# First slice in two halves of blocks, the first pair reordered, decays moved to VectorE, and low-rank matmuls in array quarters

### What is the reference?

```python
h = rms_norm(x, norm_pre)
qA, fA, iA, gA, qB, kB, vB, gB, aB, zA, zB = split(h @ w_in)
forget = lb + (1 - lb) * sigmoid(fA);  log_f = log(forget)
o_a = gated_linear_attention(silu(qA) * DK_A**-0.5, 1 - forget, iA, log_f)
o_a = head_rms_norm(o_a, head_norm_a) * silu(gA)
log_alpha = log_sigmoid(aB @ w_gla_up + b_gla) / 16      # rank 16
o_b = gated_linear_attention(qB * DK_B**-0.5, kB, vB, log_alpha)
o_b = head_rms_norm(o_b, head_norm_b) * silu(gB)
y = sigmoid(zA) * (o_a @ w_branch_a) + sigmoid(zB) * (o_b @ w_branch_b)
x = x + rms_norm(y @ w_out, norm_post)
out = x + sigmoid(x @ w_ple_gate) * rms_norm(p @ w_ple, norm_ple)
# attention:  S_t = diag(exp(log_g_t)) S_{t-1} + k_t v_t^T ;  o_t = S_t^T q_t
```

### Which lines change?

- The first slice's blocks 0 and 1 are projected, logged, scanned and centred ahead of blocks 2 and 3, whose q and f come next; the gate projections g follow the sums of squares of slice 1. Two scans stand ahead of slice 1's norm on VectorE, two behind it. Half of slice 1's squares move from VectorE to ScalarE.
- The loads of WAg move behind the second chunk of slice 1 in GpSimd's queue; the two masks are loaded ahead of slice 1.
- In the first pair VectorE gates the output, takes the state and masks the second tile's scores ahead of the pair's scans, ScalarE squares the output earlier, and TensorE's sums of squares of slice 2 come later.
- `centre` and `q_decayed` move from GpSimd to VectorE in all slices.
- The low-rank projection, 8 matmuls into 16 columns, is padded to 32 columns, and its 8 steps go to the four quarters of the array's columns in turn, two for each; the second matmul, with `wup` repeated four times, adds the quarters up over 128 rows.

```diff
     wA_d = din("w_A", [128, 16384])
-    wB_d = din("w_B", [128, 12416])
+    wB_d = din("w_B", [128, 12544])
     wz_d = din("w_z", [128, 16384])
     wab_d = din("w_ab", [128, 8, 1024])
     wout_d = din("w_out", [128, 8192])
     wple_d = din("w_ple", [128, 2048])
     wg_d = din("w_g", [128, 8192])
-    wup_d = din("w_up", [16, 256])
+    wup_d = din("w_up", [128, 256])
     vecs_d = din("vecs", [128, 26])
...
         WBg = at("WBg", BY + 16384, [4, 8, 128], BF16)
-        WBa = at("WBa", BY + 24576, [8, 16], BF16)
         Wza = at("Wza", BX, [8, 8, 128], BF16)
...
         sm_lbl, gpre, hna, hnb, bgl = vecs[:, 0:8], vecs[:, 8:16], vecs[:, 16:20], vecs[:, 20:24], vecs[:, 24:26]
+
+        WBa = at("WBa", so, [8, 32], BF16)
         sty = [small["sty0"], small["sty1"]]
...
                 sp.dma_start(out=xT[0][:, 2 * c:2 * c + 2, :], in_=xT_d[0, :, 2 * c:2 * c + 2, :]).then_inc(d_x[0][c], 16)
+            sp.wait_ge(d_wq[0], 16)
+            sp.dma_start(out=mask01, in_=mask01_d).then_inc(d_m01, 16)
+            sp.dma_start(out=maskc, in_=maskc_d).then_inc(d_mc, 16)
...
                                  in_=xT_d[s, :, 2 * c:2 * c + 2, :]).then_inc(d_x[s][c], 16)
-                if s == 1:
-                    sp.dma_start(out=mask01, in_=mask01_d).then_inc(d_m01, 16)
-                    sp.dma_start(out=maskc, in_=maskc_d).then_inc(d_mc, 16)
...
                                in_=wA_d[:, 4096 + 2048 * h:4096 + 2048 * (h + 1)]).then_inc(d_wf[h], 16)
-                pool.dma_start(out=WAg[:, 2 * h:2 * h + 2].rearrange("p a b c -> p (a b c)"),
-                               in_=wA_d[:, 8192 + 2048 * h:8192 + 2048 * (h + 1)]).then_inc(d_wgt[h], 16)
-            pool.dma_start(out=wup[0:16, :], in_=wup_d).then_inc(d_wup, 16)
-
-            def centre(j, e):
-
-                pool.wait_ge(v_sc, j + 1)
-                c4 = cE[e].rearrange("p (t i) -> p t i", t=4)
-                pool.tensor_tensor(out=lf[e].rearrange("p (t i) -> p t i", t=4), in0=c4,
-                                   in1=c4[:, :, 63:64].to_broadcast([128, 4, 128]), op=ALU.subtract).then_inc(g_d, 1)
-
-            def q_decayed(j, s, b, e):
-                pool.wait_ge(a_E, j + 1)
-                if s >= 2:
-                    pool.wait_ge(p_o, 4 * (s - 1))
-                if s < 4:
-                    pool.tensor_tensor(out=qT[s % 2][:, b, :], in0=qs[e], in1=cE[e], op=ALU.mult).then_inc(g_qT, 1)
-                else:
-                    pool.wait_ge(g_qz, min(s - 3, 2))
-                    pool.tensor_tensor(out=qT[s % 2][0:64, 2 * b, :], in0=qs[e][0:64, :], in1=cE[e][0:64, :],
-                                       op=ALU.mult).then_inc(g_qh, 1)
-
-                    pool.wait_ge(g_qh, j - 15)
-                    pool.tensor_tensor(out=qT[s % 2][64:128, 2 * b + 1, :], in0=qs[e][64:128, :],
-                                       in1=cE[e][64:128, :], op=ALU.mult).then_inc(g_qT, 1)
-                    pool.wait_ge(g_qT, j + 1)
+            pool.dma_start(out=wup, in_=wup_d).then_inc(d_wup, 16)
...
             pool.wait_ge(d_x[1][1], 16)
+            for h in range(2):
+                pool.dma_start(out=WAg[:, 2 * h:2 * h + 2].rearrange("p a b c -> p (a b c)"),
+                               in_=wA_d[:, 8192 + 2048 * h:8192 + 2048 * (h + 1)]).then_inc(d_wgt[h], 16)
             pool.dma_start(out=WAv.rearrange("p a b -> p (a b)"), in_=wA_d[:, 12288:16384]).then_inc(d_wv, 16)
-            for j in range(4):
-                centre(j, (j + 2) % 4)
-            for j in range(4):
-                q_decayed(j, 0, j, (j + 2) % 4)
             for p in range(0, 14):
...
                     pool.wait_ge(v_hT, 32)
-                    pool.dma_start(out=WBa.rearrange("p a b -> p (a b)"), in_=wB_d[:, 12288:12416]).then_inc(d_wba, 16)
+                    pool.dma_start(out=WBa.rearrange("p a b -> p (a b)"), in_=wB_d[:, 12288:12544]).then_inc(d_wba, 16)
                     pool.dma_start(out=WBqk.rearrange("p a b c -> p (a b c)"), in_=wB_d[:, 4096:8192]).then_inc(d_wbqk, 16)
...
                 state_in(G0)
-                if hh < 8:
-                    centre(j0, 0)
-                    centre(j0 + 1, 1)
-                    state_in(G1)
-                    q_decayed(j0, s, 2 * i, 0)
-                    q_decayed(j0 + 1, s, 2 * i + 1, 1)
-                else:
-                    centre(j0, 0)
-                    state_in(G1)
-                    q_decayed(j0, s, i, 0)
+                state_in(G1)
                 if p >= 1:
...
                     act.wait_ge(p_z, 2 * (s - 4))
-                act.activation(out=aT[0:16, :], in_=bankf(bank)[0:16, :], func=AF.Copy).then_inc(a_aT, 1)
+                act.activation(out=aT, in_=bankf(bank), func=AF.Copy).then_inc(a_aT, 1)
             def q_k_B(j, bq, bk):
                 act.wait_ge(p_q, j + 1)
-                act.wait_ge(g_qT, j)
+                act.wait_ge(v_qT, j)
                 act.activation(out=qs[0], in_=bankf(bq), func=AF.Copy).then_inc(a_q, 1)
...
+
             q_gate(0, 2, 0)
             q_gate(1, 3, 1)
             f_gate(0, 2, 2)
             f_gate(1, 3, 3)
-            out_gate(0, 5)
-            out_gate(1, 6)
-            q_gate(2, 0, 0)
-            q_gate(3, 1, 1)
-            f_gate(2, 0, 2)
-            f_gate(3, 1, 3)
+            log_A(0, 2, 0)
+            log_A(1, 3, 1)
+            x_squares(1, range(0, 2))
+            q_gate(2, 0, 5)
+            q_gate(3, 1, 6)
+            x_squares(1, range(2, 4))
+            f_gate(2, 0, 0)
+            f_gate(3, 1, 1)
             x_log(1)
             x_rstd(1)
-            for j in range(4):
-                log_A(j, (j + 2) % 4, j)
-            for j in range(4):
-                decays_A(j, (j + 2) % 4, j)
+            log_A(2, 0, 2)
+            log_A(3, 1, 3)
+            decays_A(0, 2, 0)
+            decays_A(1, 3, 1)
+            out_gate(0, 2)
+            out_gate(1, 3)
+            out_gate(2, 5)
+            out_gate(3, 6)
+            decays_A(2, 0, 2)
+            decays_A(3, 1, 3)
             tile_decays(0)
...
                     gates_A(j0, 0, bk[0], bk[1], xs)
+                    gates_A(j0 + 1, 1, bk[2], bk[0], xs)
                     if p == 0:
-                        out_gate(2, 5)
-                        out_gate(3, 6)
-                    gates_A(j0 + 1, 1, bk[2], bk[0], xs)
+                        o_squares(G0)
                     log_A(j0, 0, 2 * i)
...
                     decays_B(j0)
-                o_squares(G0)
+                if p >= 1:
+                    o_squares(G0)
                 if i == 1:
...
                     if j >= 4:
-                        dve.wait_ge(g_qT, j - 1)
-                else:
-                    dve.wait_ge(g_qT, j)
+                        dve.wait_ge(v_qT, j - 1)
+                else:
+                    dve.wait_ge(v_qT, j)
                 dve.tensor_tensor_scan(out=cE[e], data0=mask01, data1=lf[e], initial=0.0, op0=ALU.mult,
                                        op1=ALU.add).then_inc(v_sc, 1)
+
+            def centre(j, e):
+
+                dve.wait_ge(v_sc, j + 1)
+                c4 = cE[e].rearrange("p (t i) -> p t i", t=4)
+                dve.tensor_tensor(out=lf[e].rearrange("p (t i) -> p t i", t=4), in0=c4,
+                                  in1=c4[:, :, 63:64].to_broadcast([128, 4, 128]), op=ALU.subtract).then_inc(v_d, 1)
+
+            def q_decayed(j, s, b, e):
+                dve.wait_ge(a_E, j + 1)
+                if s >= 2:
+                    dve.wait_ge(p_o, 4 * (s - 1))
+                if s < 4:
+                    dve.tensor_tensor(out=qT[s % 2][:, b, :], in0=qs[e], in1=cE[e], op=ALU.mult).then_inc(v_qT, 1)
+                else:
+                    dve.wait_ge(g_qz, min(s - 3, 2))
+                    dve.tensor_tensor(out=qT[s % 2][0:64, 2 * b, :], in0=qs[e][0:64, :], in1=cE[e][0:64, :], op=ALU.mult)
+                    dve.tensor_tensor(out=qT[s % 2][64:128, 2 * b + 1, :], in0=qs[e][64:128, :],
+                                      in1=cE[e][64:128, :], op=ALU.mult).then_inc(v_qT, 1)
...
             h_norm(0)
-            for k in range(8):
+            def block_scan(j, s, b, e):
+                scan(j, e)
+                centre(j, e)
+                ends(j, s, b, e)
+
+            def block_decayed(j, s, b, e):
+                q_decayed(j, s, b, e)
+                k_decayed(j, s, b, e)
+
+            dve.wait_ge(d_m01, 16)
+            dve.wait_ge(d_mc, 16)
+            dve.wait_ge(v_s0, 1)
+            block_scan(0, 0, 0, 2)
+            for k in range(4, 8):
                 if k % 2 == 0:
                     dve.wait_ge(d_x[1][k // 2], 16)
                 dve.tensor_tensor(out=hT[1][:, k, :], in0=xT[1][:, k, :], in1=xT[1][:, k, :],
                                   op=ALU.mult).then_inc(v_xsq, 1)
+            block_scan(1, 0, 1, 3)
             h_norm(1)
-            dve.wait_ge(d_m01, 16)
-            dve.wait_ge(d_mc, 16)
-            dve.wait_ge(v_s0, 1)
```

(111 more changed lines are left out.)

### What does the profiler show before the change?

The page is one execution under the profiler, slowest core; times in us unless marked ns, Lnnn a source line. Parts: engine busy times, 40 slices in busy tenths (PEclk is TensorE's granted clock), DMA queues, the critical chain, the costliest instruction groups (busy, mean ns, idle before and its releaser), DMA issues.

```text
span 642.9 us, 11022 instructions; the slowest of 8 cores (638.5 to 642.9 us)
## 1 busy us (share of the span) xinstructions
PE 577.1 (90%) x3040; PEld 267.8 (42%) x3100; DVE 354.8 (55%) x589; ACT 362.7 (56%) x601; POOL 252.1 (39%) x240
## 2 busy tenths in 40 slices
PE   2857778897879999999999998999999999999896
PEld 0313334443434444444444443444444444444443
DVE  0339587796865756565633333435454444545476
ACT  5334878765675878777744254444444445444464
POOL 3004246346634577575543143332332334242200
PEclk9978779998898999999999999999999999999999
DMA  6997010003800049520083083111211021121033
GB/s 164 149 233 255 9 43 25 1 1 50 149 1 2 2 65 167 164 66 2 2 126 71 35 156 87 51 67 67 83 65 67 25 59 67 67 99 66 1 115 116
DMA packets 13050, 48.84 MB, mean 76 GB/s; under 512 B 1840, under 2 KB 1984, under 8 KB 11456
## 3 DMA queue, kind: packets, MB, share of 16 engines
q0 software_dynamic: 3632, 17.38, 16.8%
q1 hardware_dynamic: 9360, 30.75, 14.2%
HBM read 57.11 MB, written 8.39 MB: 102 GB/s over the span
## 4 chain that ended last, share of the span: by engine, by line
PE 65%; DVE 11%; DMA 8%; issue 7%; ACT 5%; POOL 2%; DVEq 1%; SPq 0%; ACTq 0%; POOLq 0%
PE bank L1090 45%; PE bank L1121 13%; DVE cE L846 3%; DMA xC<-x 3%; DMA xT<-xT 3%; DMA WAq<-w_A 2%; DVE hT L810 2%; PE bank L1178 1%; DVE Gst L893 1%; ACT hT L490 1%; PE bank L1322 1%; PE bank L1138 1%; PE bank L1164 1%; PE bank L1184 1%; DVE tg L1046 1%
## 5 line engine op out<-in xcount | busy, mean ns | idle before, releaser
L373 POOL TENSOR_TENSOR ypT<-ta,tb 128x512 bf16<-128x512 f32 x32 | 40.6, 1268 | 85.9 <-DVE tb L975 85.9
L308 POOL TENSOR_TENSOR lf<-cE 128x512 f32<-128x512 f32 x24 | 25.1, 1046 | 105.0 <-DVE cE L846 105.0
L972 DVE TENSOR_TENSOR ta<-ta,bank 128x512 f32<-128x512 f32 x32 | 22.0, 687 | 72.4 <-PE bank L1090 67.5
L1090 PE MATMUL bank<-hT,Wzb 128*128 128x512 bf16 x251 | 60.2, 379 | 0.3
L1090 PE MATMUL bank<-hT,Wza 128*128 128x512 bf16 x251 | 59.9, 379 | 0.5 <-issue 0.3
L1090 PE MATMUL bank<-Wout,ypT 128*128 128x512 bf16 x251 | 57.6, 379 | 1.9 <-POOL ypT L373 1.6
L1090 PE MATMUL bank<-Wg,x1T 128*128 128x512 bf16 x247 | 57.1, 379 | 1.2 <-ACT x1T L752 0.7
L456 POOL TENSOR_TENSOR sty<-sty,nhalf 128x1 f32<-128x1 f32 x16 | 8.8, 550 | 88.1 <-DVE sty L1005 88.1
L870 DVE COPY kt<-bank 128x512 bf16<-128x512 bf16 (+1 forms) x31 | 10.9, 353 | 51.6 <-PE bank L1149 51.6
L1090 PEld LDWEIGHTS bank<-Wout,ypT 128*128 128x128 bf16 x256 | 24.8, 98 | 31.6 <-issue 2.4
L713 ACT ACTIVATE junk_y<-bank 128x512 bf16<-128x512 f32 x32 | 19.1, 597 | 33.4 <-PE bank L1090 33.0
(11 more groups left out here) (150 smaller groups left out, 1264.3 us busy)
## 6 DMA issues: line engine op xcount, KB each, us to landing
xT<-xT SPq DMA_DIRECT2D x16, 512.0 KB, 9.3
xC<-x SPq DMA_DIRECT2D x16, 512.0 KB, 4.0
out<-yo SPq DMA_DIRECT2D x12, 512.0 KB, 2.9
stage<-w_ab SPq DMA_DIRECT2D x8, 512.0 KB, 4.4
Wza<-w_z POOLq DMA_DIRECT2D x2, 1024.0 KB, 17.7
Wzb<-w_z POOLq DMA_DIRECT2D x2, 1024.0 KB, 24.1
Wout<-w_out POOLq DMA_DIRECT2D x2, 1024.0 KB, 14.2
Wg<-w_g POOLq DMA_DIRECT2D x2, 1024.0 KB, 18.9
```

What stands on the lines that cost most here:

```text
L308: pool.tensor_tensor(out=lf[e].rearrange("p (t i) -> p t i", t=4), in0=c4, in1=c4[:, :, 63:64].to_broadcast([128, 4, 128]), op=ALU.subtrac ...
L373: pool.tensor_tensor(out=ypT[s % 2][:, fb, :], in0=ta[n % 2], in1=tb[n % 2], op=ALU.add).then_inc(g_yp, 1)
L972: dve.tensor_tensor(out=ta[n % 2], in0=ta[n % 2], in1=bankf(unit_bank(n, 2)), op=ALU.mult).then_inc(v_ya, 1)
L1090: ins = pe.matmul(out, lhsT=l, rhs=r, start=(i == 0), stop=(i == n - 1))
```

### How long did it take before?

| | |
|---|---|
| median of 3 runs | 646.02 us (644.59 to 646.52) |
| the profiled execution | 644.49 us, span of its slowest core 642.9 us |
| busy in the span | PE 577.1 us, ScalarE 362.7, VectorE 354.8, GpSimd 252.1 |
| GpSimd, centring of a block | 24 of 128x512, mean 1046 ns |

### Faster or slower?

The kernel now needs 2.8% less time.

The changed kernel took 627.8 us (625.96 to 628.6, 4 runs) against 645.31 us for the kernel before on the same chip: a ratio of 0.9723, 95% interval 0.9705 to 0.9741, or about 18 us less. The profiled execution's slowest core spans 626.5 us. Runs in which a die ran at a lower clock are left out everywhere; of the kernel with only WAg's loads put back this leaves two, without an interval.

What follows compares the result with a forecast made beforehand. Bounds differ by stage: a serial chain delays the first transposes, VectorE is full from 120 to 150 us, TensorE nearly always busy behind 220. Terms 11 + 1 + 2 + 4 = 18 us, 646 to 628; predicted 629, range 618 to 640.

Steps and rivals of the forecast that it cites:

- the start: Ahead of the first transposes of kT: two scans and slice 1's norm earlier bring them from 68.86 to about 58 us, 11 us.
- the first pair: First pair of tiles: it loses a wait of 4 us for the squares of its output, counted as 1 us.
- the decays: VectorE's pairs in branch A: four added operations at about 0.67 us, offset by undisturbed copies and kT blocks; 2 us gained.
- the quarters: Low-rank matmuls, 9.2 us busy: if array quarters overlap, two rounds replace eight; 4 us, all on the path.
- The start's two parts: Before the first transposes: WAg's loads leaving the queue bring slice 1's norm 4 us earlier; two scans go ahead of it.
- The strongest objection: Late gate projections idle TensorE, VectorE takes 2.7 us more per pair before 220 us: ends at 651 us; slower 0.06.

### Why was the prediction right, and where its terms were off?

The changed kernel took 627.8 us; 629 was predicted, in a range of 618 to 640. The direction was right, and so was the main cause, a shorter start whose lead is kept. The prediction summed 11 us for the start, 1 for the first pair, 2 for the decays and 4 for the quarters; put back one at a time they measured 10.1, nothing (1.2 the other way), 5.7 and 3.7. Both sums come to 18 us, so that the forecast is closer than its terms is luck: what the start and the first pair lacked, the decays made up.

**The main cause is the new start.** With the start of before put back into the changed kernel, and all else kept, it took 639.85 us: ratio 0.9879 (0.9851 to 0.9908) to the kernel before instead of 0.9723, so the start is worth 10 of the 18 us, give or take 2. Over the eight cores the first transposes of kT moved from 67.3 to 58.2 us, 9.1 us where 11 were predicted, and TensorE, nearly always busy behind 220 us, kept the lead to the end: the last tile's mask is 18.9 us earlier and the median core's span 17 us shorter.

**The start's two parts were weighed differently from what they measured.** The prediction took slice 1's norm to be 4 us earlier, by WAg's loads leaving the queue ahead of slice 1, and left 7 us to the two scans moved ahead of the norm. Measured, the norm is 5.5 us earlier (45.4 to 39.9 us) and the way from there to the first transposes 3.7 us shorter (21.7 to 18.0); with only centring and the decayed q moved, and the old start kept, that way was 20.2 us already, so some 2 of the 3.7 are left to the scans. With WAg's loads alone back in their old place the norm fell back to 47.4 us, the first transposes came 5.6 us later, and the kernel took 633.25 and 634.02 us, 4 us of loss by its time and 7 by its last tile; with the two scans alone put back behind the norm the first transposes came 2.7 us later and it lost 3.4 us. The first transposes put the loads first; the two losses in time, 4 and 3.4 us, do not tell them apart. The scans bring less than their own 4.0 us (two of 2.0, with centring and the copy of the ends), because other engines then end last. ScalarE has the four output gates and two loads of its tables between the exponentials of the two halves. TensorE waits for the late gate weights until 41.1 us on the slowest core, is then busy without a gap until 58.5 us, and on five of the eight cores keeps VectorE waiting for the rows of v. How much each of the two costs was not measured apart.

**The first pair's new order brought nothing, not 1 us.** The prediction counted on the end of a wait of 4 us for the squares of the output (4.21 us in the kernel before). With the first pair's old order put back into the changed kernel the ratio is 0.9705 (0.9686 to 0.9724), no worse than 0.9723. The wait at that place, now for VectorE's mask (3.9 us), did vanish with the new order, but the next thing TensorE needs is a bank that ScalarE's gates free, and these stand behind the decays in ScalarE's list; TensorE waits 4.9 us for them instead. A table load of 1.28 us stands in that chain. The Trainium skill, "ScalarE: Activation LUTs", section "What ACT_TABLE_LOAD costs", has about 1283 ns for the load itself; the trace agrees with 1.28 us.

**The decays, centring and the decayed q moved to VectorE, were the undersized term: 2 us predicted, about 5 measured.** With centring and the decayed q alone moved to VectorE, the kernel before took 642.16 us, ratio 0.9926 (0.9896 to 0.9955), 4.8 us less; taking them back out of the changed kernel cost 5.7 us. The mechanism was right in part: VectorE's copy of the ends falls from a mean of 1.03 us to 0.17 and kT's block from 1.66 to 0.95 once GpSimd does less beside them. The prediction took both back to their undisturbed length and so VectorE's pair to cost the same or 1 us less. Measured, the two savings come to 3.1 us a pair, while the four added operations take 3.6 (means of 0.69 us for centring and 1.13, not 0.67, for the decayed q): VectorE's pair became about 0.5 us longer. The Trainium skill, "SBUF — State Buffer", section "SBUF: two separate sides", says that the port pair shared by VectorE and GpSimd is an exclusive lock held for the whole instruction; the lengths here agree, also in that the operations on VectorE that read a PSUM bank with one input from SBUF kept their 0.68 us. What the sum left out is TensorE's clock. Two waits for VectorE's copy of v are only 0.65 us shorter each, but with the decays on GpSimd the granted clock from 100 to 200 us is 0.90 of full speed on the slowest core and 0.90 to 0.97 over all cores, a mix of the levels 2.4 and 1.2 GHz, against 0.97 to 1.00 without; behind a wait of 3.70 us four small matmuls took 0.58 us, behind one of 3.06 us 0.38. In the kernel before with the move alone, 3.7 of the 4.8 us arise in two pairs, where the clock rose from 0.92 and 0.84 to 1.00 and 0.91. Of TensorE's 19.45 and 17.09 busy us there before, shares of 0.08 and 0.16 make some 4.3 us lost to the clock; with the move it is 0.09 of 16.58, some 1.5. So by this estimate about 2.8 of the 3.7 us are clock; TensorE's waits for the copy of v in these pairs are 1.3 us shorter (6.0 to 4.7). That the waits cause the fall is read from these rows, not shown by a run that changes the clock alone.

**The quarters came out near the number predicted: 4 us, 3.7 measured, give or take 2.** Without them the ratio is 0.9780 (0.9758 to 0.9802). The prediction's own working, two rounds in place of eight of 9.2 busy us, would have given 6.9 us, and it took 4, all on the path, without a reason. The four groups did get some 6.3 us shorter, and some 4 of that arrived in the time, so not all of it was on the path. Eight matmuls of 512 columns take 0.54 us up to the next group instead of 1.82, a factor of 3.4, where the two halves in the scores had shown only that column groups overlap. The Trainium skill, "TensorEngine Tiling (Array Packing)", section "Theoretical Speedup", allows up to 4 for such a shape, and the trace lies below that bound.

**The strongest objection came true in part, and did not decide.** It was that TensorE idles for the late gate weights and that VectorE's load grows by 2.7 us a pair, which would end at 651 us. TensorE did wait 1.6 to 3.9 us for WAg, and on five of the eight cores its list from there on kept VectorE, and so the first transposes, waiting: 1.0 to 3.0 us in all. In the one profiled execution the four cores on which WAg landed last (41.1 to 41.9 us, the four with the longest of these waits) span 624.0 to 626.5 us, the four on which it landed at 38.0 to 38.4 span 618.1 to 623.6. VectorE's busy time over the whole kernel grew by only 16 us (354.8 to 371.1) for 52 more recorded instructions, as the others became shorter.

### What carries over to other kernels?

At a start that loads decide, ask first which transfer the serial chain needs, and move every other out of its way: two loads of 512 KB, needed later, delayed the first transposes by 5.6 us, the order of two scans by 2.7. Then look at what the moved transfer feeds, for here its late landing became one of the next limits. Before an operation is priced at its duration on the other engine, look for its neighbours that are far longer than when alone (0.17 against 1.03 us for a copy of 8 elements a row): the move shortens those too. Here shorter waits of TensorE also came with a higher granted clock, and the estimate gives the clock the larger share of the gain. A wait removed is a gain only if the next wait on the same engine does not end at the same time; follow the list of every engine that the next instruction depends on.

### What did the runs show of the hardware?

- Four column quarters of the array run eight matmuls of 128x512 by 32 columns in 0.54 us where sixteen-column ones, all into the same rows, take 1.82 us.
- The first slices' timing scatters between cores more with the new start: the first mask falls between 56.0 and 61.3 us on the eight cores of one execution, before between 67.0 and 70.1. In the changed kernel it follows the landing of WAg, between 38.0 and 41.9 us, on which TensorE's list waits.
- The two halves of the decayed q of branch B, 64 rows each, average 1.28 and 1.41 us on VectorE beside GpSimd's work (from 110 to 345 us of the changed kernel), though a block of 128 rows took 0.69 us undisturbed at the start.
